# Two-layer hybrid decoder step: the samples' conv, gates and projections woven into the last mixer group, and an earlier read-back of memory K and V

## What was changed

- The first part of the samples' stage (conv, gates, q, k, v on the engines) becomes four steps, `NSE`, woven into the last group's `mixB`, with PSUM banks 0 and 1 for it.
- The read-back of memory K and V (`pool_kvb`) is issued by GpSimd in the last `mixA`; it stood behind the barrier and a wait for the stores of the prompt's state. ScalarE now waits for those stores at step 2 of `memkv`.
- The load of `w_cq` moves from the last `mixA` to behind it.
- The barrier at the mixer's end goes; TensorE and VectorE wait for `s_mends` and TensorE for `s_xa` in its place. The other waits are semaphores of single operations.
- SBUF tiles are placed anew. The loads of state tiles 0 to 3 now go first and those of 4, 5 and of 6, 7 later; the last two share their place with memory K and V and are loaded once these have been transposed. `w_co` waits for the stores of tiles 0 to 3 and no more for 4 to 7.

```diff
-        C0a = sb("C0a", [128, 2, 2, 4, 128], F32, [par_at[0]])
-
-        C0b = sb("C0b", [128, 2, 2, 4, 128], F32, [uT_at])
-        C0c = sb("C0c", [128, 4, 2, 4, 128], F32, [keep + 16384])
-        C0t = [C0a[:, 0], C0a[:, 1], C0b[:, 0], C0b[:, 1]] + [C0c[:, i] for i in range(4)]
+        C0a = sb("C0a", [128, 4, 2, 4, 128], F32, [keep + 16384])
+        C0d = sb("C0d", [128, 2, 2, 4, 128], F32, [uT_at])
         qmask = sb("qmask", [128, 4, R, R], F32, [hT_at + 8 * GW * 2])
-        pl = [par_at[0] + 8192]
+        prod = sb("prod", [128, 4, 128], F32, [cacc_at + 4096])
+        pl = [par_at[0]]
+        C0b = sb("C0b", [128, 2, 4, 128], F32, pl)
...
+        C0t = [C0a[:, i] for i in range(4)] + [C0b[:], C0c[:], C0d[:, 0], C0d[:, 1]]
...
-        mkb = sb("mkb", [128, 2, D], BF16, pl)
-        mvb = sb("mvb", [128, 2, D], BF16, pl)
+        mkb = sb("mkb", [128, 2, D], BF16, [uT_at])
+        mvb = sb("mvb", [128, 2, D], BF16, [uT_at + 4096])
...
             for r in range(6):
-                if g == NG - 1 and r == 3:
-                    pool_cqo(e, l)
...
+                if g == NG - 1 and r == 7:
+                    pool_kvb(e, l)
...
-        NSMP = 15
+        NSMP, NSE = 12, 4
...
-        def pe_smp(e, l):
+        def pe_smp_first(e, l):
+            G = l * NG + NG - 1
+            for r in range(RTOT - 2, RTOT):
+                b, k, full = ring(G, r)
+                e.wait_ge(s_rf[b], k + 1)
             e.wait_ge(SDVE.sem, SDVE.at(l, "hsum"))
-            e.matmul(PS[:, 3, 0:4], lhsT=sel4[:, :], rhs=bif[:, :], start=True, stop=True)
-            SPE.inc(e.matmul(PS[:, 3, 4:5], lhsT=hsum[:, :], rhs=gs[:, 0:1], start=True, stop=True), l, "par")
+            e.wait_ge(SACT.sem, SACT.at(l, "zj"))
+            e.matmul(PS[:, 0, 0:4], lhsT=sel4[:, :], rhs=bif[:, :], start=True, stop=True)
+            SPE.inc(e.matmul(PS[:, 0, 4:5], lhsT=hsum[:, :], rhs=gs[:, 0:1], start=True, stop=True), l, "par")
+            yield
             yield
...
-                    ins = e.matmul(PS[32 * h:32 * h + 32, 5, j * 128:(j + 1) * 128], lhsT=cxT[:, c, 32 * h:32 * h + 32],
+                    ins = e.matmul(PS[32 * h:32 * h + 32, 1, j * 128:(j + 1) * 128], lhsT=cxT[:, c, 32 * h:32 * h + 32],
                                    rhs=w[:, h, :], start=True, stop=True)
             SPE.inc(ins, l, "qkv")
             yield
+
+        def pe_smp(e, l):
+            e.wait_ge(s_mends, 3 * (l + 1))
+            e.wait_ge(s_xa, 2 * GT * NG * (l + 1))
             e.wait_ge(SACT.sem, SACT.at(l, "qv"))
             SPE.inc(e.transpose(PS[:, 6, 0:128], qvk[:, 0, :], identf[:]), l, "qT")
             e.wait_ge(SDVE.sem, SDVE.at(l, "dg"))
...
-        def act_smp(e, l):
+        def act_smp_first(e, l):
+            yield
             e.wait_ge(SDVE.sem, SDVE.at(l, "cb"))
             SACT.inc(e.activation(out=th[:], in_=s1[:], func=AF.Tanh, scale=0.5), l, "th")
             e.wait_ge(SDVE.sem, SDVE.at(l, "fab"))
             SACT.inc(e.activation(out=gs[:, 4:5], in_=gs[:, 4:5], func=AF.Exp, scale=-1.0), l, "e0")
             e.wait_ge(SACT.sem, SACT.at(l, "e0"))
             SACT.inc(e.activation(out=gs[:, 4:5], in_=gs[:, 4:5], func=AF.Ln, bias=1.0), l, "ln")
+            yield
+            e.wait_ge(SPE.sem, SPE.at(l, "tr"))
+            SACT.inc(e.activation(out=cxT[:], in_=PS[:, 0, :].bitcast(BF16)[:, 0:256].rearrange("p (a x) -> p a x", a=2),
+                                  func=AF.Copy), l, "cxT")
             e.wait_ge(SDVE.sem, SDVE.at(l, "im"))
             SACT.inc(e.activation(out=gs[:, 8:10], in_=gs[:, 8:10], func=AF.Exp), l, "e1")
             SACT.inc(e.activation(out=gs[:, 10:11], in_=gs[:, 7:8], func=AF.Exp, scale=-1.0), l, "e3")
             yield
-            e.wait_ge(SPE.sem, SPE.at(l, "tr"))
-            SACT.inc(e.activation(out=cxT[:], in_=PS[:, 2, :].bitcast(BF16)[:, 0:256].rearrange("p (a x) -> p a x", a=2),
-                                  func=AF.Copy), l, "cxT")
-            yield
             e.wait_ge(SPE.sem, SPE.at(l, "qkv"))
-            SACT.inc(e.activation(out=qvk[:, 0:2, :], in_=PS[:, 5, 0:256].rearrange("p (a x) -> p a x", a=2),
+            SACT.inc(e.activation(out=qvk[:, 0:2, :], in_=PS[:, 1, 0:256].rearrange("p (a x) -> p a x", a=2),
                                   func=AF.Copy), l, "qv")
-            SACT.inc(e.activation(out=qvk[:, 2, :], in_=PS[:, 5, 256:384], func=AF.Copy, scale=KS), l, "k")
-            yield
+            SACT.inc(e.activation(out=qvk[:, 2, :], in_=PS[:, 1, 256:384], func=AF.Copy, scale=KS), l, "k")
+            yield
...
-        def dve_smp(e, l):
+        def dve_smp(e, l, first):
...
+            if first:
+                yield
+                pe("par")
+                SDVE.inc(e.tensor_copy(out=par[:], in_=PS[:, 0, 0:5]), l, "par")
+                e.wait_ge(s_sld, 512 * (l + 1))
+                b, n, full = ring_z(l, 1)
+                e.wait_ge(s_rf[b], n + 1)
+                b, n, full = ring_z(l, 0)
+                e.wait_ge(s_rf[b], n + 1)
+                tt("pr0", prod[:, 0:3, :], cs[:], rb[:, 0:3, :], ALU.mult)
+                tt("pr1", prod[:, 3, :], xms[:], rb[:, 3, :], ALU.mult)
+                after("pr1")
+                SDVE.inc(e.tensor_reduce(out=s1[:], in_=prod[:].rearrange("p j x -> p x j"), axis=AX.X, op=ALU.add), l, "cv")
...
+                yield
+                act("th")
...
+                yield
+                act("e1")
+                ts("dg", dg[:], identf[:], g(8), ALU.mult)
+                yield
+                return
+            e.wait_ge(s_mends, 3 * (l + 1))
             SDVE.inc(e.memset(PS[:, 4, 0:128], 0.0), l, "num0")
...
-        def pool_smp(e, l):
-            e.wait_ge(s_mst, 64 * (l + 1))
+        def pool_kvb(e, l):
+            b, k, _ = ring(l * NG + NG - 1, RM + 1)
+            e.wait_ge(s_rf[b], k + 1)
             for b in range(2):
                 e.wait_ge(s_kvs[b], 128)
             for w, name, s_w in ((mkb, "mk_o", s_mkl), (mvb, "mv_o", s_mvl)):
                 e.dma_start(out=w[:], in_=O[name][l].rearrange("(t p) d -> p t d", p=128)).then_inc(s_w, 16)
+
+        def pool_smp(e, l):
...
-            for i in range(4, 8):
+            for i in range(4):
...
-            b, k, _ = ring(G, RM + 1)
-            e.wait_ge(s_rf[b], k + 1)
-            c_load(e, l, 2)
-            c_load(e, l, 3)
             e.wait_ge(s_rfull, ring_z(l, 1)[2])
-            for i in range(4, 8):
+            for i in range(4):
                 c_load(e, l, i)
             e.wait_ge(s_szero, 3 * (l + 1))
...
-            c_load(e, l, 0)
-            c_load(e, l, 1)
+            c_load(e, l, 4)
+            e.wait_ge(s_op, 4 * (G + 1))
+            c_load(e, l, 5)
...
 
             def fill():
                 b, k = i % 2, i // 2
+                if i < NMK * l + 2:
+                    e.wait_ge(SACT.sem, SACT.at(l, "k"))
                 if k > 0:
                     e.wait_ge(s_mev[b], k)
                 return PS[:, b, :]
...
+                if q == 2:
+                    e.wait_ge(s_mst, 64 * (l + 1))
...
                     if g + 1 < NG:
                         merge(pe_mixB(e, l, g), 12, pe_mixA(e, l, g + 1), 22)
                     else:
-                        for _ in pe_mixB(e, l, g):
-                            pass
+                        merge(pe_mixB(e, l, g), 12, pe_smp_first(e, l), NSE)
                 pe_mix_end(e, l)
-                nb += 1
-                barrier(e, nb)
                 merge(pe_smp(e, l), NSMP, pe_memkv(e, l), NMK)
                 nb += 1
                 barrier(e, nb)
...
                         merge(pool_mixB(e, l, g), 12, pool_mixA(e, l, g + 1), 22)
                     else:
                         pool_smp_rows(e, l)
+                        pool_cqo(e, l)
                         for _ in pool_mixB(e, l, g):
                             pass
-                nb += 1
-                barrier(e, nb)
                 pool_smp(e, l)
                 nb += 1
                 barrier(e, nb)
                     sp_rows(e, l)
                 sp_smp_rows(e, l)
                 sp_mix_end(e, l)
-                nb += 1
-                barrier(e, nb)
+                e.wait_ge(s_mfull, NMK * l + 4)
+                c_load(e, l, 6)
+                c_load(e, l, 7)
                 sp_smp(e, l)
                 nb += 1
                 barrier(e, nb)
```

More of the change, by code:

```diff
@@ L223, in build_nc @@
         zj = sb("zj", [128, 128], F32, pl)
+        ymix = sb("ymix", [128, 2, 128], BF16, pl)
+        ymixTs = sb("ymixTs", [128, 8, R], BF16, pl)
         assert pl[0] <= uT_at
@@ L235, in build_nc @@
         assert pl[0] <= hT_at
-        C0a = sb("C0a", [128, 2, 2, 4, 128], F32, [par_at[0]])
-        C0b = sb("C0b", [128, 2, 2, 4, 128], F32, [uT_at])
-        C0c = sb("C0c", [128, 4, 2, 4, 128], F32, [keep + 16384])
-        C0t = [C0a[:, 0], C0a[:, 1], C0b[:, 0], C0b[:, 1]] + [C0c[:, i] for i in range(4)]
+        C0a = sb("C0a", [128, 4, 2, 4, 128], F32, [keep + 16384])
```

(93 more changed lines are left out.)

## The computation

```python
for l in range(2):
    mk, mv = rmsnorm(mem) @ w_ck[l], rmsnorm(mem) @ w_cv[l]      # prompt's memory K, V: outputs too
    for x in (prompt, samples):
        p = rmsnorm(x) @ w_in[l]                                # gMLP z, mLSTM xm, o, input and forget gates
        u, v = split(gelu(z)); v = rmsnorm(v)                   # gMLP: u * (tril(W_s) v + b)
        conv_act = silu(causal_conv4(xm, state_conv))           # mLSTM
        q, k, v = conv_act @ wq, conv_act @ wk / sqrt(128), xm @ wv
        ig, lf = ig_pre + b_i, log_sigmoid(fg_pre + b_f)
        # samples, one token: m1 = max(lf + m0, ig)
        # C1 = exp(lf+m0-m1) * C0 + exp(ig-m1) * k v^T ; n1 likewise ; h = q C1 / max(|q n1|, exp(-m1))
        x += concat(y_gmlp, sigmoid(o) * (rmsnorm(h) + skip * conv_act)) @ w_out[l]
        x += softmax(rmsnorm(x) @ w_cq @ mk^T / 16) @ mv @ w_co  # samples use their own cached K, V
        x += relu(rmsnorm(x) @ w_up)**2 @ w_down
```

## Baseline

| | us |
|---|---|
| median of 3 runs | 2392.79 (2276.72 to 2483.92) |
| the profiled execution: its own time | 2283.09 |
| its span, slowest core (5) | 2281.4 |
| spans of all cores | 2245.8 to 2281.4, granted TensorE clock 0.917 to 0.928 |
| busy share of the span | TensorE 85%, VectorE 48%, ScalarE 39%, GpSimd 29% |

### Its profile

The page is one execution under the profiler, slowest core; times in us unless marked ns, Lnnn a source line. Parts: engine busy times, 40 slices in busy tenths (PEclk is TensorE's granted clock), DMA queues, the critical chain, the costliest instruction groups (busy, mean ns, idle before and its releaser), DMA issues.

```text
span 2281.4 us, 37987 instructions; the slowest of 8 cores (2245.8 to 2281.4 us)
## 1 busy us (share of the span) xinstructions
PE 1932.4 (85%) x12658; PEld 1056.3 (46%) x12658; DVE 1085.1 (48%) x2519; ACT 899.9 (39%) x1994; POOL 672.9 (29%) x864
## 2 busy tenths in 40 slices
PE   3799887556898999999968989855679899999998
PEld 2466554323345454545425656532234454545453
DVE  2555776538745222222226686754784523131307
ACT  2655754345545111111107566633455530303033
POOL 3333332010025333333323443411002351515052
PEclk9799987778999999999977888977899999999999
DMA  9467006358557131311053000166765721313103
GB/s 161 97 105 135 32 1 131 84 155 279 175 196 121 19 56 19 56 19 19 1 74 55 2 1 1 30 130 167 241 203 191 147 52 24 51 24 51 19 1 149
DMA packets 135864, 198.15 MB, mean 87 GB/s; under 512 B 11334, under 2 KB 94230, under 8 KB 135676
## 3 DMA queue, kind: packets, MB, share of 16 engines
q0 software_dynamic: 62688, 65.84, 19.1%
q1 hardware_dynamic: 72988, 129.90, 17.9%
HBM read 239.64 MB, written 22.04 MB: 115 GB/s over the span
## 4 chain that ended last, share of the span: by engine, by line
PE 66%; DVE 13%; issue 7%; ACT 6%; DMA 5%; POOL 1%; DVEq 0%; another core or an unknown queue 0%; SPq 0%; ACTq 0%; POOLq 0%
PE PS L2160 20%; PE PS L2179 19%; PE PS L765 6%; PE PS L1744 4%; PE PS L1770 3%; DVE KV L2021 2%; PE PS L609 2%; DMA Win<-w_in 2%; PE PS L1844 1%; DMA qb<-hqd 1%; PE PS L575 1%; ACT hct L934 1%; DVE cacc L998 1%; DVE hn L481 1%; PE PS L671 1%
## 5 line engine op out<-in xcount | busy, mean ns | idle before, releaser
L2160 PE MATMUL PS<-hfT,Wup 128*128 128x420 bf16 (+1 forms) x2560 | 454.9, 339 | 1.9 <-ACT hfT L2203 1.9
L2179 PE MATMUL PS<-Wdn,aT 128*128 128x512 bf16 x2048 | 445.1, 380 | 0.0
L2222 ACT ACTIVATE rl<-PS 128x420 f32<-128x420 f32 (+1 forms) x320 | 164.9, 515 | 622.8 <-PE PS L2160 618.5
L2160 PEld LDWEIGHTS PS<-hfT,Wup 128*128 128x128 bf16 x2560 | 249.8, 98 | 196.4 <-issue 4.4
L2323 POOL TENSOR_TENSOR aT<-rl 128x420 bf16<-128x420 f32 (+1 forms) x320 | 285.5, 894 | 161.1 <-ACT rl L2222 161.0
L2179 PEld LDWEIGHTS PS<-Wdn,aT 128*128 128x128 bf16 x2048 | 200.1, 98 | 244.5 <-issue 5.7
L2272 DVE TENSOR_TENSOR xP<-PS,xP 128x512 f32<-128x512 f32 x256 | 174.4, 690 | 212.9 <-PE PS L2179 212.7
L2263 DVE TENSOR_TENSOR xS<-PS,xS 16x512 f32<-16x512 f32 x64 | 41.2, 679 | 434.1 <-PE PS L2171 433.4
L765 PE MATMUL PS<-Wout,hT 128*128 128x512 bf16 x512 | 141.8, 429 | 0.0
L1263 POOL TENSOR_TENSOR small<-small,mhalf 128x4 f32<-128x4 f32 x32 | 69.6, 2176 | 240.5 <-DVE small L1100 240.5
L609 PE MATMUL PS<-hT,Win 128*128 128x256 bf16 x1024 | 124.4, 279 | 3.0 <-DVE cV L1071 2.0
(11 more groups left out here) (331 smaller groups left out, 2843.0 us busy)
## 6 DMA issues: line engine op xcount, KB each, us to landing
KV<-ck SPq DMA_DIRECT2D x32, 1024.0 KB, 8.2
KV<-cv SPq DMA_DIRECT2D x32, 1024.0 KB, 5.7
qb<-hqd SPq DMA_DIRECT2D x32, 512.0 KB, 5.5
Wup<-w_up POOLq DMA_DIRECT2D x16, 1024.0 KB, 8.7
Wdn<-w_down POOLq DMA_DIRECT2D x16, 1024.0 KB, 15.6
xP<-xp SPq DMA_DIRECT2D x8, 1024.0 KB, 10.6
Win<-w_in POOLq DMA_DIRECT2D x8, 1024.0 KB, 26.8
y_p<-yo SPq DMA_DIRECT2D x16, 512.0 KB, 2.6
```

The costliest lines, as they stand in the source:

```text
L2160: ins = e.matmul(ps[:, 0:t1 - t0], lhsT=Wup[:, c % 3, kk, fc * 128:(fc + 1) * 128], rhs=hfT[:, kk, t0:t1], start=kk == 0, stop=kk == 7)
L2179: ins = e.matmul(ps, lhsT=aT[:, fc, j * 128:(j + 1) * 128], rhs=Wdn[:, (2 * fq + fc // 4) % 3, fc % 4, hf * 512:(hf + 1) * 512], start=fc ...
L2222: e.activation(out=rl[:, q % 2, 0:t1 - t0], in_=PS[:, i % 6, 0:t1 - t0], func=AF.Relu).then_inc(s_ff[i % 6], 1)
```

## Timing with the edit

Run time went up by 0.83%.

The changed kernel takes 2301.16 us (median of 5) against 2287.81 us for the one before in the same comparison. The ratio is 1.0083, with a 95% interval of 1.0066 to 1.0099: slower by 0.8%, where 2266 us was forecast. Its profiled execution took 2298.14 us. In some executions of either kernel cores show a lower granted clock and the time is 5 to 9% longer; the ratios leave these out, so they are not exactly the ratios of the medians.

The account below looks back on a forecast made before the run. Latency was taken to hold TensorE between mixer and attention. A 30 us ceiling, less 8 us per layer (16 in all), left a net 14 to 16 us of 2281: 2266 us forecast, range 2240 to 2305.

Parts of the forecast that it names:

- the wait for the samples' rows: In the last mixer group, VectorE's woven conv waits for the samples' rows: 2 us per layer.
- that shared traffic: The samples' rows, behind two state loads fewer, share the queues with memory K, V and w_cq; 2 us of waiting allowed.
- The strongest way to the other side: Rows land as late as before, holding the last mixB 10 to 14 us per layer, woven work on top: about 2290 us.
- The cost of weaving itself: Woven VectorE products, a 512-element reduction and a dozen small steps in the latency-bound last mixB: some 4 us per layer.
- The gain behind the mixer: Between mixer and attention, waits of 19.3 us (layer 0) and 11.0 us (layer 1) vanish; 30 us is the ceiling.
- the crowding behind it: Eight more memkv steps fall beside the state updates and tiles 6 and 7 load late: 2 us per layer.
- the store and the read-back that the prediction named: Between mixer and attention, the path runs through the prompt's state store and memory V's read-back: 19.3 and 11.0 us.

## Afterwards

### Why the prediction was wrong

- **The term that failed: the wait for the samples' rows.** The change puts the samples' conv into VectorE's instruction stream inside the last mixer group, ahead of the prompt's masked scores `ST`, and this step needs the samples' rows of conv, n and m. The prediction allowed 2 us per layer for that wait. It measured 20.3 us in layer 0 and 14.2 us in layer 1 (means of the cores; 22.0 and 15.4 on the slowest), 34.5 us in sum against 4. This is the main cause of the slowdown. With those twelve small transfers per layer issued ahead of the state loads, and nothing else changed, the waits fell to 4.1 and 3.0 us and the time from 2301.16 to 2268.37 us: from 0.8% slower to 0.6% faster, each against the kernel before in its own comparison.
- **Why the sizing failed.** The prediction counted loads: four ahead of the rows and no more six, so the rows should leave earlier. What counts is the time that the queue takes to issue them, and this the change had altered. The six loads of before took 6.8 + 8.8 us in SyncE's queue on the slowest core:

```profile
368.81 6.81 SPq L1614 DMA_DIRECT2D C0b<-sC  x2
375.71 8.84 SPq L1614 DMA_DIRECT2D C0c<-sC  x4
```

The four took 27.0 us on the slowest core with the read-back of memory K and V beside them. In layer 1 the four did issue sooner than the six (the first row left 10.6 us after the first load, before the change 12.8; means of the cores), but there the rows themselves were held: from the first to the last it took 15.2 us against 8.3, and the last landed 5.4 us after its issue against 2.3. With the read-back behind the mixer again, and the rows still behind the loads, the four loads took 6.3 us on the slowest core and the wait was 11.6 and 2.1 us. The prediction named that shared traffic and then gave it next to no price. The Trainium skill, page "DMA: Bandwidth & Descriptors", section "Issuing engines are not separate DMA queues", says that transfers started by SyncE, ScalarE or GpSimd run interleaved on the same 16 DMA engines. The trace agrees: with GpSimd's read-back beside them, the issue of SyncE's four loads took 21.2 us and not 5.5 in layer 0, and 10.3 and not 4.7 in layer 1 (means of the cores).
- **The strongest way to the other side was the right mechanism and nearly the right price.** It had the rows land as late as before the change, hold the last mixer group by 10 to 14 us per layer, and gave about 2290 us. Before the change the last row landed 11.2 and 8.8 us after the start of the group's second `ST`, which is about where the woven step now stands (layer 0 / 1, mean of the cores). The hold was 20.3 and 14.2 us, so the rows came later still, in layer 0 with an issue 9 us later than before the change, and the time was 2301. The prediction gave this way no chance of its own, and the sum went by 2 us, although the two lines it was read from, `ST` at 386.49 and the last row's issue at 392.65, lie 6.2 us apart.
- **The cost of weaving itself: 4 us per layer forecast, some 6.4 measured.** The mixer grew by 27.0 and 20.6 us; without the waits 6.7 and 6.4 remain. With the rows issued first the same subtraction leaves 6.2 and 6.3, with the read-back late 6.0 and 6.9. With the weaving undone the growth was 0.5 and 0.4 us. Of the 6.4 us, 2.6 us on the slowest core are the VectorE instructions between the wait's end (401.84) and the prompt's `ST` (404.42); the rest was not taken apart.
- **The gain behind the mixer came near its forecast in part by luck.** A ceiling of 30 us (19.3 in layer 0, 11.0 in layer 1) less 4 for the crowding behind it made 26; measured were 12.2 + 13.0 = 25.2 us. The ceiling was read from the slowest core, whose wait in layer 0 was the longest of the eight: from the prompt's state being ready to the transposes of memory V it was 13.8 and 11.2 us in the mean of the cores, 25.0 in sum. The crowding did not show: those transposes follow the last output projection 10.9 and 8.1 us sooner than before, and the whole stretch to attention became shorter by more than that. What brought the rest was not taken apart. The path in layer 1 was also another one than the store and the read-back that the prediction named. On six of the eight cores, the slowest among them, the chain went through the samples' conv and gates on VectorE and ScalarE; in layer 0 it did so on four. From layer 1 of the slowest core before the change (the conv's sum, two lines of ScalarE's, the transposes):

```profile
1519.57 1.03 DVE s L1483
1522.84 1.28 ACT L1416
1525.85 0.92 ACT mkT L1720
1527.01 1.93 PE PS L1684 x16
```

Memory V had landed at 1526.3 there, so the two paths ended within 1 us of each other, and only both parts of the change together bring much: the stretch of layer 1 took 81.1 us before, 81.2 with the weaving but a late read-back, 77.3 with the early read-back but no weaving, and 68.1 with both.
- **The sum, then.** Forecast: 30 gained, 16 paid. Measured in the mean of the cores: 25.2 gained behind the mixer, 47.6 paid in it, 22.4 net, and the mean span grew by 22.1. The slowest core's span grew by 15.0, less than the mean, because the slowest core is another one (5 before, 3 after) and the spread of the cores had narrowed.
- **What the weaving was worth.** With it undone and the early read-back kept, the kernel took 2263.67 us (0.9930); woven, with the rows first, 2268.37 (0.9939). The intervals overlap. The woven form gains 12.4 and 8.2 us behind the mixer over the unwoven one (68.8 and 69.1 against 81.2 and 77.3) and pays 9.8 and 8.8 us in it, so even with most of the wait gone it brings nothing that is measured. The two differ in the place of the rows as well; the unwoven kernel with its rows first was not run. What helped in this change is what remains without the weaving: memory K and V read back early, the barrier gone, the transfers in their new order. How much each of these brings was not tried by itself.
- **Left open.** The kernel with the weaving undone is faster by some 16 us in its measured time. Its profiled execution, one of the two longest of seven, has eight spans that are only 5.3 us shorter in the mean. Over all seven the mean span is 10.4 us shorter than over twelve executions of the kernel before (2253.5 against 2263.9), and the slowest core's is 16.6 us shorter (2264.3 against 2280.9). So some 6 us of the gain are in how far the slowest core lies from the mean, and what sets that was not tested. Nor was the end of the samples' stage tested: on the slowest core ScalarE and GpSimd stood 7.4 and 12.5 us at its barrier in the changed kernel, where state tiles 0 to 3 took a median of 10.5 us to be stored, and tiles 2 to 7 of the kernel before 3.3 to 3.4. That the stores hold this barrier is argued, not shown.

### What to carry to other kernels

Before work is woven into an in-order stream, ask of each of its inputs when it lands, not only whether the engine has room: a 2.6 us step put into VectorE's stream ahead of the prompt's `ST` cost a 20 us wait in layer 0, because its rows of 0.1 to 24 KB stood behind four state loads of 512 KB in a queue that a read-back on another engine had slowed. Issue the small transfers that a step waits for ahead of the large ones nobody needs yet. And when a transfer is moved earlier, price what it does to the transfers already in that stretch, by the time that their queue takes to issue them.

### What the runs showed of the hardware

The issue of a DMA on SyncE is no fixed cost. Two state loads took 1.05 us to issue where the DMA engines were busy for 0.09 of the time (390 to 395 on the slowest core before the change), four took 6.3 us beside the load of `w_cq` and 27.0 us with the read-back of memory K and V as well (slowest core of each kernel, layer 0). In the second case one issue alone held the queue for 15.7 us, and everything behind it, down to a row of 0.1 KB, waited with it. It need not be a large transfer that is held: on another core the four loads issued in 10.0 us and the 24 KB row behind them took 17.2. On the slowest core these read-backs themselves landed 7.3 and 12.8 us after their issue, and the state loads in a median of 26.4 us. While TensorE stood idle for 24 us at this place, its granted clock was 0.50, the lower level (1.2 GHz), and it stayed there until 416, some 3.5 us into the output projections that followed.
